# Two-layer decoder step on one core: a turning for the maxima, rotary scores first, two banks for new tokens' values

### Which function is being tuned?

```python
def _online_update(carry, s, c_blk):
    m, l, acc = carry
    m_new = jnp.maximum(m, s.max(axis=-1))
    alpha = jnp.exp(m - m_new)
    p = jnp.exp(s - m_new[..., None])
    l_new = l * alpha + p.sum(axis=-1)
    acc_new = acc * alpha[..., None] + jnp.einsum('bhtp,bpr->bhtr', p, c_blk.astype(jnp.float32))
    return (m_new, l_new, acc_new)
...
    def page_step(carry, inp):
        ...
        k = _mla_keys(c_blk, kpe_blk, pos, w_uk, g_k)
        sc = jnp.einsum('bthd,bphd->bhtp', q, k).astype(jnp.float32) * MLA_SCALE
        return _online_update(carry, sc, c_blk), None
...
    k_new = _mla_keys(c_new, kpe_new, pos_new, w_uk, g_k)
    ...
    m, l, acc = _online_update(carry, sc, c_new)
```

### Which lines change?

A page step (k, j) is page j of group k. The new tokens' products move to other steps and alternate between PSUM banks 4 and 5. Each waits for the copy of the product two before it, and the masked probabilities `pz` are formed one page earlier, at page 4. The running maximum multiplies a tile of ones instead of the identity, and TensorE turns that tile instead of multiplying it by ones. In `scores_of` the rotary scores come ahead of the pages' latent scores and carry the start flags; the latent scores carry the stop flags.

```diff
-NEW_VALUES = [(1, 6), (1, 7), (2, 0), (2, 1), (2, 2), (2, 3), (2, 4), (3, 0)]
+NEW_VALUES = [(1, 7), (2, 0), (2, 2), (2, 3), (2, 4), (2, 5), (2, 6), (3, 0)]
...
-                    if k == 1 and j == 5:
+                    if k == 1 and j == 4:
                         dve.wait_ge(s.pnT_ps, L + 1)
                         tell(tt(pz, over_heads(ps[0:TS, 5, 0:TS], TS, DB, TS), per_head(tokmask[:], TS, DB, TS), ALU.mult), s.pz_ready, L)
                     if (k, j) in NEW_VALUES:
                         b = NEW_VALUES.index((k, j))
                         dve.wait_ge(s.acc_ps, DB * L + b + 1)
-                        tell(cp(acc[0:TS, b, :], ps[0:TS, 5, 0:RW]), s.acc_ready, DB * L + b)
+                        tell(cp(acc[0:TS, b, :], ps[0:TS, 4 + b % 2, 0:RW]), s.acc_ready, DB * L + b)
...
-                    tell(ts(dg, ident[:], sm[:, 1:2], None, ALU.mult), s.pd_ready, n0)
+                    tell(ts(dg, ones[:], sm[:, 1:2], None, ALU.mult), s.pd_ready, n0)
...
                         if b == 0:
                             pe.wait_ge(s.pz_ready, L + 1)
-                        else:
-                            pe.wait_ge(s.acc_ready, DB * L + b)
-                        mm(ps[0:TS, 5, 0:RW], pz[:, b, :], ck[0:TS, :], start=True, stop=True).then_inc(s.acc_ps, 1)
+                        if b >= 2:
+                            pe.wait_ge(s.acc_ready, DB * L + b - 1)
+                        mm(ps[0:TS, 4 + b % 2, 0:RW], pz[:, b, :], ck[0:TS, :], start=True, stop=True).then_inc(s.acc_ps, 1)
...
+                    for c in range(2):
+                        for half in range(0, P, 64):
+                            for r in range(2):
+                                w = slice(64 * r, 64 * r + 64)
+                                mm(ps[half:half + 64, r, P * c:P * c + P], rotT[w, c, half:half + 64], qrz[w, 2 * r:2 * r + 2, 64 * b:64 * b + 64], start=c == 0, stop=False)
                     for j in range(G):
                         page, so_ = pcT(k * (G // 2) + j // 2), 64 * (j % 4)
                         for c in range(2):
                             for half in range(0, P, 64):
                                 o_ = (j % 2) * R + c * P + half
-                                mm(ps[half:half + 64, j // 4, so_:so_ + 64], page[:, o_:o_ + 64], qt[:, c, 64 * b:64 * b + 64], start=c == 0 and j % 4 == 0, stop=False)
-                    for c in range(2):
-                        for half in range(0, P, 64):
-                            for r in range(2):
-                                w = slice(64 * r, 64 * r + 64)
-                                ins = mm(ps[half:half + 64, r, P * c:P * c + P], rotT[w, c, half:half + 64], qrz[w, 2 * r:2 * r + 2, 64 * b:64 * b + 64], start=False, stop=c == 1)
+                                ins = mm(ps[half:half + 64, j // 4, so_:so_ + 64], page[:, o_:o_ + 64], qt[:, c, 64 * b:64 * b + 64], start=False, stop=c == 1 and j % 4 == 3)
                     ins.then_inc(s.ps_ps, 1)
...
                 def maxima_over(k):
                     pe.wait_ge(s.pd_ready, L * DB * NG + k + 1)
-                    mm(ps[:, 7, 384:512], ones[:], dg, start=True, stop=True).then_inc(s.pmb_ps, 1)
+                    tp(ps[:, 7, 384:512], dg, ident[:]).then_inc(s.pmb_ps, 1)
```

### What did one profiled run look like?

One profiled execution on the slowest core, in us unless ns is written; L12 is line 12 of the kernel. 1 busy time (PEld: TensorE's weight loads), 2 busy tenths in 40 slices (PEclk: granted clock), 3 DMA queues, 4 the chain that ended last, 5 costly groups with the idle time before them and its releaser, 6 DMA issues.

```text
span 2827.7 us, 54687 instructions
## 1 busy us (share of the span) xinstructions
PE 2774.8 (98%) x18037; PEld 1641.3 (58%) x18037; DVE 1890.2 (67%) x3801; ACT 880.6 (31%) x1903; POOL 329.6 (12%) x467
## 2 busy tenths in 40 slices
PE   8999999999999999999999999999989999999999
PEld 5666677764455555555466667777545555555554
DVE  3566655557798878886245666555578887888842
ACT  1333333332333333331013333333323333333300
POOL 0111000002011111110010000000111111111100
PEclk9999999999999999999999999999999999999999
DMA  7222222326334444543532222232353444445422
GB/s 285 71 65 68 70 72 73 72 67 177 101 104 132 125 117 125 169 135 132 210 122 59 66 69 70 72 74 72 108 143 102 124 118 133 114 138 179 119 99 86
DMA packets 528941, 313.72 MB, mean 111 GB/s; under 512 B 360009, under 2 KB 512146, under 8 KB 525586
## 3 DMA queue, kind: packets, MB, share of 16 engines
q1 hardware_dynamic: 526912, 309.41, 38.1%
q10 hardware_dynamic: 1746, 0.81, 0.1%
HBM read 287.63 MB, written 89.60 MB: 133 GB/s over the span
## 4 chain that ended last, share of the span: by engine, by line
PE 86%; DVE 9%; ACT 2%; issue 1%; DMA 0%; POOL 0%; SPq 0%; DVEq 0%; ACTq 0%
PE ps L1918 29%; PE ps L1512 13%; PE ps L1997 8%; PE ps L1932 4%; PE ps L1949 4%; PE ps L1746 4%; PE ps L1506 3%; PE ps L1711 2%; PE ps L1771 2%; PE ps L1518 2%; PE ps L1523 2%; PE ps L1937 1%; ACT U L730 1%; PE ps L1718 1%; DVE w_in L1396 1%
## 5 line engine op out<-in xcount | busy, mean ns | idle before, releaser
L875 ACT ACTIVATE w_in<-ps 128x512 f32<-128x512 f32 x512 | 305.7, 597 | 726.3 <-PE ps L1918 719.8
L1918 PE MATMUL ps<-w_uk,region 128*128 128x512 f32 x1040 | 473.5, 598 | 0.0
L1396 DVE TENSOR_REDUCE w_in<-w_in 128x8 f32<-128x512 f32 x512 | 351.3, 686 | 72.2 <-ACT w_in L875 56.6
L1512 PE MATMUL ps<-w_in,xT 128*128 128x256 f32 (+6 forms) x1360 | 379.0, 432 | 2.1 <-DMA w_in<-in_w_in 1.6
L1512 PEld LDWEIGHTS ps<-w_in,xT 128*128 128x128 f32 (+1 forms) x1360 | 247.2, 186 | 113.0 <-issue 69.2
L1918 PEld LDWEIGHTS ps<-w_uk,region 128*128 128x128 f32 x1040 | 187.4, 191 | 211.1 <-issue 210.3
L1918 PE MATMUL ps<-w_uk,xT 128*128 128x512 f32 x672 | 309.0, 604 | 0.0
L604 POOL TENSOR_TENSOR rs<-us,mhalf 128x1 f32<-128x1 f32 (+4 forms) x132 | 130.9, 991 | 1334.3 <-DVE us L1034 730.1
L1918 PEld LDWEIGHTS ps<-w_uk,xT 128*128 128x128 f32 x672 | 122.8, 193 | 134.4 <-issue 134.1
L1918 PE MATMUL ps<-w_uk,W 128*128 128x512 f32 x336 | 151.7, 593 | 0.5 <-ACT w_in L875 0.5
L1746 PE MATMUL ps<-region,W 96*128 96x512 f32 (+3 forms) x384 | 147.1, 495 | 0.1
(11 more groups left out here) (403 smaller groups left out, 4079.3 us busy)
## 6 DMA issues: line engine op xcount, KB each, us to landing
pages_by_quarter<-in_cache_ckv SPq DMA_DIRECT2D x512, 128.0 KB
region<-pages_by_quarter SPq DMA_DIRECT2D x80, 512.0 KB, 4.0
region<-in_cache_ckv SPq DMA_DIRECT2D x320, 128.0 KB, 2.2
w_in<-pages_by_quarter SPq DMA_DIRECT2D x48, 512.0 KB, 4.1
w_in<-in_cache_ckv SPq DMA_DIRECT2D x192, 128.0 KB, 2.2
w_in<-in_w_in SPq DMA_DIRECT2D x16, 1240.0 KB, 11.1
mix_quarters<-xn SPq DMA_DIRECT2D x16, 512.0 KB, 3.7
region<-in_cache_kpe SPq DMA_DIRECT2D x512, 16.0 KB
```

What stands on the lines that cost most here:

```text
L875: tell(act.activation(sqb[j % 4], ps[:, j if k == 0 and j < 2 else 2 + j % 2, :], ACT.Square), s.pkn_sq, np_)
L1396: tell(dve.tensor_reduce(pst[:, 0, j * H:j * H + H], heads(sqb[j % 4], H), X, ALU.add), s.pkn_red, np_)
L1512: ins = mm(out, xT[:, k, 0:T], w_in[:, k, c0:c0 + w], start=k == 0, stop=k == KD - 1)
L1918: ins = mm(ps[:, key_bank(k, j), :], page[:, o_:o_ + P], w_uk[:, c, :], start=c == 0, stop=c == 1)
```

### How long did it take before?

| what | value |
| --- | --- |
| time, median of 3 runs | 2830.61 us (2829.61 to 2831.42) |
| profiled execution: its time / its span | 2829.48 us / 2827.7 us |
| TensorE busy (PE) | 2774.8 us, 98% of the span |
| TensorE weight loads (PEld) | 1641.3 us, 58% |
| VectorE busy (DVE) | 1890.2 us, 67% |
| ScalarE busy (ACT) | 880.6 us, 31% |
| GpSimd busy (POOL) | 329.6 us, 12% |
| chain that ended last | PE 86%, DVE 9%, ACT 2% |

### Did it help?

Run time went down by 1.3%.

The changed kernel took 2792.33 us (median of 4 runs, 2791.46 to 2793.91) against 2830.11 us before (4 runs), 37.8 us less; the ratio is 0.9867 with a 95% interval of 0.985 to 0.9884. The profiled execution had a span of 2790.6 us, 37.1 us less than before.

A forecast was written before the change was run, and what follows sets the result against it. The prediction took TensorE, busy for 98% of the span, to bound the kernel. New tokens' values 19 us, maxima 7 us and rotary scores first 4 us sum to 30 us off 2830.6 us: about 2800 us, range 2793 to 2813.

The forecast's parts named there:

- TensorE sets the end: Whole kernel: TensorE, busy 98% of the span, sets its end; VectorE, busy 67%, keeps up.
- 1 us of small waits: New tokens' values: small TensorE waits expected to go too, added as 1 us to 14.5 + 3.6, making 19 us.
- two such stretches: Eight key passes after a wait, 5.40 us instead of 3.60, counted once in each layer: 3.6 us to gain.
- a smoother start of the values: Page scores run into the values in the same tiling; with rotary scores first, estimated 0.06 us a group, 4 us.
- The 0.17 us gap in the weight loads: Ahead of the values, at the change from half to full rows; forecast to fall between rotary and page scores.
- The feared way to a slower end: Half-row tiles opening banks stall both changes 0.3 us each in 64 groups, 38 us, about 2839 us; slower: chance 0.03.
- The sum of 30 us: Whole change: 19 us new tokens' values, 7 us maxima, 4 us rotary scores first, taken off 2830.6 us.
- the new tokens' part: New tokens' products and probabilities: waits and slow key passes go, 14.5 + 3.6 + 1 = 19 us.
- the range: Forecast end of the whole kernel: 2793 to 2813 us around 2800 us.

### Why the time fell by more than was forecast

The main cause of the measured outcome, 37.8 us less, is that the second PSUM bank for the new tokens' products took away TensorE's waits for VectorE to copy the product before out of the only bank. With the two banks alone the kernel took 2813.19 us instead of 2830.66, 17.5 us less; in its trace the page groups are 14.5 us shorter, and group 2 of each layer shrank from 29.97 to 22.64 us. Further gains are the order of the scores (0.148 us in each of 64 groups, 9.5 us) and the turning (0.112 us in each, 7.2 us).

- That TensorE sets the end, so that what leaves its queue comes off the end: held. Each of the three parts alone made the kernel faster, and over groups 5 to 31 of both layers the new order alone saves 8.0 us, the turning alone 6.0 us and the whole change 14.0 us, so there they add up. VectorE kept up.
- That nearly all of 14.5 us of TensorE's waits for VectorE (11.0 for copies, 3.5 for the masked probabilities) and 3.6 us of slow key passes behind them go, 19 us with 1 us of small waits: about right in size, with an inside that differed. With products, probabilities and banks changed alone, the page groups were 17.0 us shorter in the trace, and the kernel took 22.3 us less. The 1 us of small waits did not come off: waits for copies still take 1.0 us after the whole change, and those for ScalarE 3.5 us instead of 1.3. More time than forecast came back from key passes at the lower clock: the forecast counted two such stretches, one a layer, and the trace before has four, of some 1.4 to 1.8 us each. Two stand behind the 2.98 us waits and one behind a wait for the probabilities, but the fourth (eight key passes of 5.40 us from 689.28 us on) stands ahead of all these waits. That its absence after the change comes from the change is not shown.
- That the moved steps put more room between probabilities and first product (one page more by the forecast, in fact two: pages 5 and 6 of a group before, 4 and 7 after): this half of the edit is worth little alone. With the steps moved and one bank the kernel took 2827.17 us, 3.5 us less; the wait for the probabilities went, while waits for copies stood at 12.3 us in the place of 11.0.
- That the turning saves one pass of 0.11 us in 64 groups, 7 us: held. Alone it shortened a steady group from 18.985 to 18.873 us.
- That rotary scores first are worth 0.06 us a group, 4 us: this is the step that failed. It is 0.148 us a group (18.985 to 18.837 us with the new order alone), 9.5 us. The forecast took the change from half rows to full rows merely to move, and priced a smoother start of the values, which came: they take 1.83 us instead of 1.89. The 0.17 us gap in the weight loads that it pointed at went nowhere; it now stands ahead of the page scores. What it missed is the other side: page scores, which use full rows, paid 0.09 us for passing into the half-row rotary scores (2.01 us, and 1.92 when the values follow). The keys pay nothing for having the rotary scores behind them, 3.53 us to the first score with either kind first. With the rotary scores between two halves of the page scores the group took 18.998 us, no gain, since one passage in and one out remain. The Trainium skill, "TensorEngine Tiling (Array Packing)", section "Key Properties", says that changing the tiling mode drains TensorE; the trace is in line with it, with 0.148 us for one such change less (three instead of four from a group's keys to the next 128*128 pass).
- The feared way to a slower end, 0.3 us of stalls on the way from the keys into the rotary scores and again from these into the page scores, a price that no row of the trace before gives, did not come: the rotary scores take 0.60 us in either place.
- Not forecast at all: 3.0 us of the shorter span lie outside the page groups, 2.4 us of them ahead of the first layer's first score, where no code changed. There the granted clock from 50 to 100 us was 0.93 before and 0.97 after. The kernels of the experiments had 0.93 to 1.00 there. Such differences come between executions of one program too: 19 executions of the kernel before, taken beside those of the parts, took 2825.18 to 2835.84 us, and the granted clock over the launch was 0.997 in the fastest and 0.993 in the slowest. Whether the 3.0 us are of this kind alone is not settled.

The gains of the three parts alone, 22.3, 13.3 and 8.4 us by their medians, sum to 44 us and not to 37.8. In their traces 2.3, 4.1 and 3.2 us of the gain lie outside the page groups, where the whole change has 3.0 us once; that this explains the excess is likely, not shown.

The sum of 30 us thus lacked 5.5 us for the order and some 3 us outside the groups, and was 1.6 us too high for the new tokens' part, whose share of the 34.1 us in the page groups is 34.1 - 9.5 - 7.2 = 17.4 us; the range had no room for this.

### What carries over to other kernels?

When two engines hand a PSUM bank back and forth, look at how far the reader runs behind; a second bank took away waits that later steps alone did not. Order small products so that the array's tiling changes as few times as possible, and put the odd tiling next to a change that has to be paid anyway. Price each boundary on both its sides, from the blocks ahead and behind, not from the one idle gap that the profile names.

### What did the runs show of the hardware?

A wait of TensorE can cost more than its length, but not always. Behind waits of 2.98 us eight key passes took 5.40 us instead of 3.60 in the kernel before. Behind its 2.5 us waits key passes ran at full speed, four in 1.98 us, while with the turning alone they were slow behind a wait of 2.50 us too (four in 2.99 us), and with the new order alone the eight passes behind one of the two 2.98 us waits took 3.70 us. From 731 to 734 us, behind the first of the 2.98 us waits, the granted clock was 0.50, 1.2 instead of 2.4 GHz, and the weight loads of the key passes begin 0.85 us apart instead of 0.43. The clock fell without such a wait too, behind the products of eight columns (L1834) in group 1: from 690 to 693 us it was 0.50 in the kernel before. The Trainium skill, "TensorE: Matmul & The Clock Gate", section "What's actually happening", ties the clock to how busy the engine has been; the trace agrees in part, with 0.95 granted from 715 to 750 us before and 1.00 after, once the waits were gone, while behind waits of about 2.5 us it fell in one execution and not in another.
